# Three gate tiles as the last loads of a fused decoder layer, and whole weight tiles ahead of them

### What is the reference?

```python
mod = silu(c) @ w_ada + b_ada                    # c: (1, 2048), w_ada: (2048, 3 * 2048)
shift, scale, gate = split(mod, 3)
u = x * (1 + scale) + shift                      # x: (1, 1024, 2048), float32
h = u @ w_in                                     # w_in: (2048, 8704 columns)
p_in, p_gate, q, k, v, a_gate, g_merge = split(h)
y_pool = pool_mixer(p_in) * silu(p_gate)
y_attn = sliding_window_attention(q, k, v, sinks) * silu(a_gate)
g_pool, g_attn = split(sigmoid(g_merge), 2)
merged = g_pool * (y_pool @ w_pool_up) + g_attn * (y_attn @ w_attn_up)
out = merged @ w_out                             # w_out: (2048, 2048)
result = layernorm(2 ** 0.25 * x + gate * out, ln_g, ln_b)
```

### Which lines change?

The gate tiles are placed anew: twelve after weight tiles 2, 5, ... 35, one after tile 50, and three as the last loads of the stream, behind all weights. Their last tile is loaded and summed in two halves (`last_mod_column`). All weight tiles are loaded and split whole; only the very last is multiplied in plain float32. The first two output chunks are gated inside the loop, the third behind it and ahead of the last three gate tiles, the fourth at the end in two halves of 256 columns; ScalarE copies the fourth product out of PSUM, and VectorE reads the spread gate from PSUM there. A column is spread to rows by a product of the broadcast column with the identity (`spread`), without copies by GpSimd or VectorE. The normalization has one short step less. The diff, cut:

```diff
-TAIL_PARTS = (2, 2, 2, 2, 4, 4)
-TAIL = len(TAIL_PARTS)
-WHOLE = (("out", 2, 3), ("out", 3, 3))
+HALF = NB // 2
+LAST_PARTS = 2
+WHOLE = ("out", 3, 3)
+OUT_COLS = (slice(0, NB), slice(NB, 2 * NB), slice(2 * NB, 3 * NB), slice(3 * NB, 3 * NB + HALF),
+            slice(3 * NB + HALF, D))
...
-GATE_AFTER = (2, 5, 8, 10, 13, 15, 17, 19, 21, 23, 25, 27, 30, 33, 36, 39)
+GATE_AFTER = (2, 5, 8, 11, 14, 17, 20, 23, 26, 29, 32, 35, 50)
...
+STREAM += [("mod", _n) for _n in range(2 * NK + len(GATE_AFTER), 3 * NK)]
...
-AT_GATE = (47, 49, 51, 53)
-AT_Z = (68, 70, 73)
+AT_GATE = (38, 41, 44)
+AT_Z = (68, 70)
...
+        last_out = arena[:, 7680:8192]
...
-                tail = tile[1] - (NW - TAIL) if tile[0] == "w" else -1
-                if tail < 0:
+                if tile == ("mod", 3 * NK - 1):
+                    for i in range(LAST_PARTS):
+                        sp.dma_start(raw[:, n % RAW, part_cols(i)], source(tile)[:, part_cols(i)]
+                                     ).then_inc(part_landed[i], 16)
+                else:
                     sp.dma_start(raw[:, n % RAW], source(tile)).then_inc(landed[n % RAW], 16)
-                else:
-                    for i, cols in pieces(tile[1]):
-                        sp.dma_start(raw[:, n % RAW, cols], source(tile)[:, cols]
-                                     ).then_inc(part_landed[i], 16)
...
-        @block.gpsimd
-        def _(pool):
-            def repeat(dst, col):
-
-                n = col.shape[1]
-                return nc.gpsimd.tensor_copy(dst.rearrange("p (k n) -> p k n", k=n),
-                                             col.unsqueeze(2).broadcast_to([P, n, P]))
-
-            pool.wait_ge(cols_landed, 16)
-            repeat(pscale_rep, pscale_col).then_inc(pscale_rep_made, 1)
-            repeat(ln_rep[:, 0], g_col).then_inc(ln_rep_made, 1)
-            repeat(ln_rep[:, 1], b_col).then_inc(ln_rep_made, 1)
-
-            pool.wait_ge(mixed_done, 2)
-            for n in range(4):
-
-                pool.wait_ge(mod_made, 2 * NK + 4 * n + 4)
-                repeat(spread[:, n * NB:(n + 1) * NB], mod[:, 2 * NK + 4 * n:2 * NK + 4 * n + 4]
-                       ).then_inc(spread_made, 1)
...
-                if WEIGHTS[m] in WHOLE:
+                if WEIGHTS[m] == WHOLE:
                     return
-                s = slot(("w", m))
-                if m < NW - TAIL:
-                    wait_landed(act, ("w", m))
+                wait_landed(act, ("w", m))
                 if m - HI >= N1:
                     act.wait_ge(w_used, m - HI + 1)
-                for n, (_, cols) in enumerate(parts(m)):
-                    if m >= NW - TAIL:
-                        i = pieces(m)[n][0]
-                        act.wait_ge(part_landed[i], 16)
-                    nc.scalar.copy(hi[:, m % HI, cols], raw[:, s, cols]).then_inc(w_hi, 1)
-
+                nc.scalar.copy(hi[:, m % HI], raw[:, slot(("w", m))]).then_inc(w_hi, 1)
...
+            act.wait_ge(w_used, used("out", 3, 3))
+            nc.scalar.copy(last_out, ps[:, 3]).then_inc(out_copied, 1)
...
-            dve.wait_ge(c_made, 1)
-            for n in range(4):
-                nc.vector.tensor_copy(c_rep[:, n * NB:(n + 1) * NB].rearrange("p (k n) -> p k n", k=4),
-                                      c_act[:, 4 * n:4 * n + 4].unsqueeze(2).broadcast_to([P, 4, P])
-                                      ).then_inc(c_rep_made, 1)
...
+            def last_mod_column():
+
+                n = 3 * NK - 1
+                for i in range(LAST_PARTS):
+                    part = raw[:, slot(("mod", n)), part_cols(i)]
+                    dve.wait_ge(part_landed[i], 16)
+                    wait(dve, mod_part, i)
+                    first = bias[:, n:n + 1] if i == 0 else mod_sum[:, i - 1:i]
+                    total = mod[:, n:n + 1] if i == LAST_PARTS - 1 else mod_sum[:, i:i + 1]
+                    nc.vector.tensor_tensor_reduce(out=part, in0=part, in1=c2[:, part_cols(i)], scale=0.5, scalar=first,
+                                                   op0=ALU.mult, op1=ALU.add, accum_out=total
+                                                   ).then_inc(mod_made if i == LAST_PARTS - 1 else mod_part, 1)
...
             def gated(n):
 
-                dve.wait_ge(w_used, used("out", n, 3))
-                dve.wait_ge(row_copied, n + 1)
+                cols = OUT_COLS[n]
+                width = cols.stop - cols.start
                 wait(dve, z_made, n)
-                nc.vector.tensor_tensor(m_attn, ps[:, n], gate_row[:, n * NB:(n + 1) * NB], ALU.mult
-                                        ).then_inc(zg_made, 1)
+                if n < 3:
+                    dve.wait_ge(w_used, used("out", n, 3))
+                    dve.wait_ge(row_copied, n + 1)
+                    product, row = ps[:, n], gate_row[:, cols]
+                else:
+                    dve.wait_ge(out_copied, 1)
+                    dve.wait_ge(row_done, n + 1)
+                    product, row = last_out[:, (n - 3) * HALF:(n - 2) * HALF], ps[:, 10 - n, 0:HALF]
+                nc.vector.tensor_tensor(m_attn[:, 0:width], product, row, ALU.mult).then_inc(zg_made, 1)
 
             def residual(n):
 
-                cols = slice(n * NB, (n + 1) * NB)
+                cols = OUT_COLS[n]
                 dve.wait_ge(x_copied, 4)
                 dve.wait_ge(zg_made, n + 1)
-                nc.vector.scalar_tensor_tensor(z[:, cols], z[:, cols], ALPHA, m_attn, ALU.mult, ALU.add
+                nc.vector.scalar_tensor_tensor(z[:, cols], z[:, cols], ALPHA, m_attn[:, 0:cols.stop - cols.start],
+                                               ALU.mult, ALU.add
                                                ).then_inc(z_made, 1)
 
             def statistics(n):
                 dve.wait_ge(z_made, n + 1)
-                nc.vector.bn_stats(stats[:, n], z[:, n * NB:(n + 1) * NB]).then_inc(stats_made, 1)
+                cols = OUT_COLS[n]
+                for h in range(cols.start // HALF, cols.stop // HALF):
+                    nc.vector.bn_stats(stats[:, h], z[:, h * HALF:(h + 1) * HALF]).then_inc(stats_made, 1)
...
-            for n in range(3):
+            for n in range(2):
                 steps.setdefault(AT_Z[n], []).append(lambda n=n: gated(n))
                 steps.setdefault(AT_Z[n] + 1, []).append(lambda n=n: residual(n))
-            steps.setdefault(AT_Z[1] + 2, []).append(lambda: statistics(0))
+                steps.setdefault(AT_Z[n] + 2, []).append(lambda n=n: statistics(n))
             for t in range(NW - N1):
                 split_w(N1 + t)
                 for step in steps.get(t, ()):
                     step()
                 if t in GATE_AFTER:
                     mod_column(2 * NK + GATE_AFTER.index(t))
-            statistics(1)
+            gated(2)
+            residual(2)
             statistics(2)
-            gated(3)
-            residual(3)
-            statistics(3)
+            for n in range(2 * NK + len(GATE_AFTER), 3 * NK - 1):
+                mod_column(n)
+            last_mod_column()
+            for n in (3, 4):
+                gated(n)
+                residual(n)
+                statistics(n)
...
-            nc.vector.tensor_tensor(ln_c[:, 5:6], ln_c[:, 4:5], ln_c[:, 4:5], ALU.mult).then_inc(newton, 1)
+            nc.vector.scalar_tensor_tensor(ln_c[:, 5:6], ln_c[:, 4:5], ln_c[:, 4:5], ln_c[:, 2:3], ALU.mult, ALU.mult
+                                           ).then_inc(newton, 1)
             scale(2)
             dve.wait_ge(newton, 2)
-            nc.vector.tensor_tensor(ln_c[:, 5:6], ln_c[:, 5:6], ln_c[:, 2:3], ALU.mult).then_inc(newton, 1)
+            nc.vector.tensor_scalar(ln_c[:, 5:6], ln_c[:, 5:6], -0.5, 1.5, ALU.mult, ALU.add).then_inc(newton, 1)
             scale(3)
             dve.wait_ge(newton, 3)
-            nc.vector.tensor_scalar(ln_c[:, 5:6], ln_c[:, 5:6], -0.5, 1.5, ALU.mult, ALU.add).then_inc(newton, 1)
+            nc.vector.tensor_tensor(ln_c[:, 6:7], ln_c[:, 4:5], ln_c[:, 5:6], ALU.mult).then_inc(newton, 1)
             dve.wait_ge(newton, 4)
-            nc.vector.tensor_tensor(ln_c[:, 6:7], ln_c[:, 4:5], ln_c[:, 5:6], ALU.mult).then_inc(newton, 1)
-            dve.wait_ge(newton, 5)
...
+            def spread(bank, at, column):
+
+                return nc.tensor.matmul(ps[:, bank, at * P:(at + 1) * P], column.broadcast_to([P, P]), ident[:],
+                                        start=True, stop=True)
+
             pe.wait_ge(ident_landed, 16)
+            pe.wait_ge(c_made, 1)
             for n in range(4):
-                pe.wait_ge(c_rep_made, n + 1)
                 for j in range(4):
-                    ins = turn(n, j, c_rep[:, (4 * n + j) * P:(4 * n + j + 1) * P])
+                    ins = spread(n, j, c_act[:, 4 * n + j:4 * n + j + 1])
                 ins.then_inc(c_spread, 1)
-            pe.wait_ge(pscale_rep_made, 1)
+            pe.wait_ge(cols_landed, 16)
             for n in range(2):
```

(111 more changed lines are left out.)

### Where does the old version spend its time?

The page is one execution under the profiler, slowest core; times in us unless marked ns, Lnnn a source line. Parts: engine busy times, 40 slices in busy tenths (PEclk is TensorE's granted clock), DMA queues, the critical chain, the costliest instruction groups (busy, mean ns, idle before and its releaser), DMA issues.

```text
span 503.1 us, 4078 instructions; the slowest of 8 cores (497.2 to 503.1 us)
## 1 busy us (share of the span) xinstructions
PE 400.4 (80%) x1564; PEld 255.2 (51%) x1564; DVE 338.3 (67%) x324; ACT 188.0 (37%) x197; POOL 11.0 (2%) x11
## 2 busy tenths in 40 slices
PE   1678875868678659885899798988779999999990
PEld 1533322323223224654667587766467777777660
DVE  3446265444535651885999888788877779897866
ACT  1600000000000003563675653555546677666530
POOL 3000000000000000000000000040000000000000
PEclk9978898897889798998899989999988999999996
DMA  7999999999999999999999999999999999999922
GB/s 211 300 323 336 342 338 343 339 332 328 319 344 333 339 339 337 342 328 333 345 333 341 333 340 335 328 334 341 340 332 339 337 341 329 340 341 302 318 100 83
DMA packets 24642, 160.19 MB, mean 318 GB/s; under 512 B 2992, under 2 KB 3120, under 8 KB 6320
## 3 DMA queue, kind: packets, MB, share of 16 engines
q1 hardware_dynamic: 23760, 157.42, 93.0%
q10 hardware_dynamic: 864, 2.53, 2.1%
HBM read 158.89 MB, written 1.05 MB: 318 GB/s over the span
## 4 chain that ended last, share of the span: by engine, by line
DMA 66%; PE 17%; DVE 10%; ACT 4%; issue 1%; SPq 1%; DVEq 0%; ACTq 0%
DMA raw<-w_in 45%; DMA raw<-w_mod 9%; DMA raw<-w_up 8%; PE ps L779 5%; DVE lo L525 5%; DMA raw<-w_out 4%; ACT hi L376 4%; PE ps L738 4%; DVE raw L516 2%; PE ps L733 2%; PE ps L734 2%; PE ps L791 1%; PE ps L940 1%; PE ps L781 1%; PE ps L784 1%
## 5 line engine op out<-in xcount | busy, mean ns | idle before, releaser
L525 DVE TENSOR_TENSOR lo<-raw,hi 128x2048 fp32r<-128x2048 f32 (+2 forms) x80 | 170.1, 2133 | 56.4 <-ACT hi L376 56.1
L376 ACT CAST hi<-raw 128x2048 fp32r<-128x2048 f32 (+2 forms) x80 | 141.8, 1779 | 120.5 <-DMA raw<-w_in 88.6
L516 DVE CUSTOM_DVE_ANT_0 raw<-raw,c,columns_sb 128x2048 f32<-128x2048 f32 x48 | 112.7, 2349 | 89.5 <-DMA raw<-w_mod 86.5
L779 PE MATMUL ps<-raw,x_in 128*128 128x512 f32 x128 | 79.8, 782 | 47.6 <-DMA raw<-w_in 38.2
L733 PE MATMUL ps<-hi,u_own 128*128 128x512 f32 x232 | 96.6, 416 | 23.1 <-ACT hi L376 22.8
L734 PE MATMUL ps<-hi,u_own 128*128 128x512 f32 x232 | 93.3, 402 | 0.0
L779 PEld LDWEIGHTS ps<-raw,x_in 128*128 128x128 f32 x128 | 30.4, 249 | 90.8 <-DMA raw<-w_in 55.3
L738 PE MATMUL ps<-lo,u_own 128*128 128x512 f32 x232 | 68.8, 415 | 6.2 <-DVE lo L525 5.6
L733 PEld LDWEIGHTS ps<-hi,u_own 128*128 128x128 f32 x232 | 44.8, 193 | 39.4 <-ACT hi L376 18.9
L738 PEld LDWEIGHTS ps<-lo,u_own 128*128 128x128 f32 x232 | 43.0, 195 | 25.4 <-DVE lo L525 17.3
L398 ACT CAST u_own<-x_in 128x128 fp32r<-128x128 f32 x16 | 4.8, 298 | 135.7 <-DVE x_in L542 135.7
(11 more groups left out here) (90 smaller groups left out, 224.2 us busy)
## 6 DMA issues: line engine op xcount, KB each, us to landing
raw<-w_in SPq DMA_DIRECT2D x68, 1024.0 KB, 19.8
raw<-w_mod SPq DMA_DIRECT2D x48, 1024.0 KB, 20.9
raw<-w_up SPq DMA_DIRECT2D x16, 1024.0 KB, 20.0
raw<-w_out SPq DMA_DIRECT2D x10, 1024.0 KB, 18.7
raw<-w_out SPq DMA_DIRECT2D x8, 512.0 KB, 18.2
x_in<-xt ACTq DMA_DIRECT2D x4, 512.0 KB, 10.8
raw<-w_out SPq DMA_DIRECT2D x8, 256.0 KB, 13.7
arena<-w_grp SPq DMA_DIRECT2D x1, 1024.0 KB, 19.5
```

Of the source, the lines that this page charges most:

```text
L376: nc.scalar.copy(hi[:, m % HI, cols], raw[:, s, cols]).then_inc(w_hi, 1)
L516: nc.vector.tensor_tensor_reduce(out=tile, in0=tile, in1=c2[:], scale=0.5, scalar=bias[:, n:n + 1], op0=ALU.mult, op1=ALU.add, accum_out=m ...
L525: nc.vector.tensor_tensor(lo[:, s, cols], raw[:, s, cols], hi[:, m % HI, cols].bitcast(F32), ALU.subtract).then_inc(w_lo, 1)
L779: nc.tensor.matmul(ps[:, bank], u_full[:, k, T:], raw[:, s, n * NB:(n + 1) * NB], start=k == 0, stop=k == NK - 1)
```

### How fast was the old version?

| | us |
|---|---|
| Median of 3 runs | 505.59 (505.45 to 506.67) |
| The profiled execution | 504.9 |
| Its span on the slowest core (core 6) | 503.1 |
| Spans of the eight cores | 497.2 to 503.1 |
| TensorE busy in the span | 400.4 (80%) |
| VectorE busy | 338.3 (67%) |
| ScalarE busy | 188.0 (37%) |
| GpSimd busy | 11.0 (2%) |

### What was expected?

Loads bound the kernel until about 480 us, then VectorE sets the end: 490.1 instead of 493.49, and 0.1 less normalization. In all about 3.5 us less gives 502.1 us, range 500.4 to 504.0.

### Faster or slower?

Run time went down by 0.56%.

| | before | after |
|---|---|---|
| Median, all runs on the first chip | 504.79 us (8 runs, 503.92 to 506.67) | 502.59 us (8 runs, 501.25 to 503.82) |
| Ratio after to before | | 0.9944, 95% interval 0.9927 to 0.9962 |
| Span of the slowest core | 503.1 us (core 6) | 500.7 us (core 3) |

The medians differ by 2.2 us; the ratio stands for 0.56%, or 2.8 us. The forecast was 502.1 us, 3.5 less than the 505.59 us of the first three runs; the measured median lies 0.5 above it.

What follows compares the result with a forecast made beforehand.

Steps and rivals of the forecast that it cites:

- Main cause: End of stream: weight tiles land three loads earlier, so TensorE finishes the last one around 483 us, out of the way.
- The sum: Behind the last split: landing about 474.1, chunk three 2.3, gate tiles 7.05, last halves about 2.5, ending 490.1 instead of 493.49.
- from there VectorE sets the end: After the last split (ready near 478.3): VectorE's gating, statistics and gate reductions set the end, 490.1 us.
- The new start moves nothing: Kernel start: products replacing copies and transposes gain no time, as eight tiles are being loaded meanwhile.
- The way to slower: Attention stage: weights one eighth faster, TensorE falls behind, loads pause, about 507.5 us; chance of slower 0.05.

### Why was the prediction right, and where it was not?

**Main cause, as predicted.** In the kernel before, the last weight tiles landed together with the end of the stream, and TensorE's products for them ended at 491.14 us, 6.7 us behind the last load. With three gate tiles as the last loads, the last weight tiles land three loads earlier, and TensorE's products ended at 483.76, before the last load. The test ran on a second chip. With everything of the change kept and only the gate tiles put back where they were, the kernel took 506.90 us beside 507.20 for the kernel before (ratio 1.0006, interval 0.9968 to 1.0044), while the changed kernel took 497.78 on that chip. So the place of the gate tiles is the cause of the gain: without it the rest of the change gives nothing. Whether the gate tiles would give as much without the rest was not tried, and which part of the gain belongs to the three at the end and which to the even spacing of the first twelve was not separated.

**The sum.** Predicted was: last split tile lands at 474.1, gating of the third chunk done 480.6, three gate reductions until 487.6, the halves of the last chunk until 490.1, against 493.49 before. Measured on the slowest core: 474.83, 481.27, 488.45 and 491.19. (493.49 and 491.19 are where the step behind the statistics starts; the statistics end 0.1 us earlier, a small misreading in the prediction.) On this core the chain was VectorE's, as predicted, and it ran 1.1 us late: 0.7 by the landing, 0.2 by the reductions and 0.2 by the halves. The landing of that tile differs from core to core by more than this, from 467.7 to 474.8 us, so that the forecast of 502.1 came within 0.5 of the measured 502.59 is closer than the sum can promise.

**The step that did not hold on the second chip: "from there VectorE sets the end".** The trace on the first chip shows VectorE on its slowest core without a wait behind the last split, starting its reductions 1.2 us and more behind the landings. But the same kernel with one of these 2.35 us reductions left out took 498.10 us beside 497.78 on the second chip: nothing gained. On the slowest core VectorE waited 1.67 us for the next gate tile instead. A reduction less helps only as far as VectorE is behind the landings, and on most cores there it was level with them: the last load set the end. How much a reduction less would bring on the first chip was not tried. The landings in its trace leave 1.2 us at most on the slowest core, as the second of the three gate tiles landed at 482.3 and its reduction began at 483.53; on three other cores of that trace (1, 2 and 4) VectorE already waited 0.3 to 0.6 us for one of these tiles.

**What the prediction did not see: the size depends on TensorE's clock, and on when the stream ends.** The forecast took the products of a weight tile at 2.7 us, as in the trace before, where the granted clock was 1.00 from 400 us until they ended and a product started every 0.23 us. On the second chip the granted clock of cores 0 to 3 was 0.81 from 400 us on. A weight tile took 3.15 us there and a load 3.08 to 3.10, so TensorE fell behind the stream. With the gate tiles in their old places its products ended 10.4 us behind the last load; on a core of the same execution with a clock of 1.00 and the same last landing it was 7.4 us. The change took either distance away. The cores with the lower clock gained 8.7 us by it and the other four 4.0, where the ratio on the first chip stands for 2.8. So about half of the gain on the slower cores goes with the clock, if the two halves of the chip differ in nothing else. The rest was not taken apart; at the full clock, too, the products there ended 7.4 us behind the last load, beside 6.7 on the first chip, as the loads came faster and ended earlier.

In that stretch all of cores 0 to 3 were at 0.81, with TensorE busy all the time. This agrees with the Trainium skill, page "TensorE: Matmul & The Clock Gate", Part 1: a peak-current limit can take a whole die to 13/16 of the clock, which is 0.8125. The Trainium skill has this happen, on the same page, once three cores of a die run dense products. Here the measurements differ: on the first chip all cores ran the same products at 1.00 between 440 and 460 us, TensorE busy 18.8 to 19.7 of 20 us. What an individual chip grants has to be read from its trace.

**The new start moves nothing: right.** With it alone the kernel took 506.69 us beside 507.20, with overlapping runs. It lets the first reduction start 1.6 us earlier (13.46 instead of 15.03), and the second waits for its load 3.8 us instead of 1.8.

**Whole tiles.** The prediction gave no term to loading and splitting the last weight tiles whole, and with that alone the kernel had a ratio of 0.9987, interval 0.9960 to 1.0013. The pieces had been cut to let TensorE start sooner on a tile. Before the change it was busy all 10 us from 475 to 485, so a sooner start could bring little; this reading agrees with the result and was not tested further.

**The way to slower did not happen.** It was that denser weights in the attention stage would make TensorE fall behind and the loads pause. TensorE was busy 45.4 of 50 us there instead of 44.7, and the loads' share stayed at 1.00. The margin was thin on two cores: at a granted clock of 0.86 TensorE was busy 49.5 and 48.9 of the 50 us, and the share was 1.00 even so.

### What carries over to other kernels?

When a stream of loads bounds a kernel, order it by how much work follows each load: put last what needs only a short step on an engine that keeps up with the stream, and look at the distance from the last load to the last product, before and after, to size the gain. Once that distance is gone, shortening the work on the engine that runs beside the stream buys little or nothing, as the 2.35 us taken away on the second chip did. An engine whose time for a tile is near the load's time (2.7 against 3.1 us here) can fall behind on a chip that grants a lower clock (3.15 against 3.1), and a change that gives it time at the end is then worth more.

### What did the runs show of the hardware?

The same kernel ran with TensorE's granted clock at 1.00 from 440 us on in one chip, and at 0.81 on cores 0 to 3 of another: products of 128x512 then started every 0.26 instead of 0.23 us. The kernel before differed little between the chips for all that, 504.79 and 507.20 us, while the kernel after took 502.59 and 497.78, less on the chip with the lower clock. The traces show where that comes from: on the second chip the stream ends earlier (in the kernel after the last load landed at a median of 477.9 us over the eight cores, instead of 481.8), and only the kernel after, with TensorE out of the way, ends with its loads. The loads were a little faster there throughout: between 20 and 460 us the eight cores had 336 to 337 GB/s in the kernel after on the first chip and 339 to 340 on the second. That is 0.9%, by our estimate about 4 us of 460. Why the rate differs stays open.
